# Second feed-forward layer: gate/up pairs as seven products of 256 columns, weight sums on GpSimd, phases of four pairs

### What is the reference?

```python
def swiglu(h, w_in, w_out):
    gate, up = jnp.split(h @ w_in, 2, axis=-1)
    return (jax.nn.silu(gate) * up) @ w_out
...
        h = rmsnorm(x, norm_ffn_g[layer]) * (1.0 + scale_f) + shift_f
        x = x + gate_f * swiglu(h, ffn_w_in[layer], ffn_w_out[layer])
    return rmsnorm(x, final_norm_g)
```

### What was edited?

Layer 2 becomes `Seven(k)`, run by `swiglu_seven`. Phases hold four hidden tiles (4, 4, 4, 4, 4, 2), each followed by eight outs, so there are 48 outs in place of 16 with as many matmuls in all. The first four pairs stay as before ("plain"). For the other 18, gate and up against early and late tokens (256 each), with the rows in a low and a high half, is a 2 x 2 block product, and it is made with seven block products in place of eight. Each is 4 row tiles x 3 terms = 12 matmuls of 256 columns into one of three banks, of which two of the products accumulate on others; ScalarE copies the bank's state between (the snapshots, `snap`), VectorE adds bank and snapshot (`part`).

The left operands of four products are sums of weight blocks (T1 to T4, in scratch), made by GpSimd in `seven_pool`. The right operands are block sums of `h`, made once in plain pairs 1 and 2 by VectorE, ScalarE and GpSimd (`row_sums_*`). So a pair now has seven items to split, of 4 tiles each, in place of two of 8. Items are prepared one step ahead in place of two. In a pair of the seven kind they are spread over ScalarE's and VectorE's lists between the snapshots and parts. A weight chunk is free when its items and all sums are made. Out steps use two banks in place of three.

```diff
+HALF = S // 2
+SEVEN_PER, PLAIN = 4, 4
...
+        for k0 in range(0, KH, SEVEN_PER):
+            kt = min(SEVEN_PER, KH - k0)
+            for j in range(k0, k0 + kt):
+                st = SevenStep("plain" if pairs < PLAIN else "seven", j, j - k0)
+                st.chunks = [k.weights.plan(w_in, i * HID + j * P, P) for i in range(2)]
+                st.base = n
+                if st.kind == "plain":
+                    st.units = [Unit(k, n + i, st.chunks[i]) for i in range(2)]
+                    n += 2
+                else:
+                    n += 4
+                pairs += 1
+                self.steps.append(st)
+                self.order += st.chunks
+            for j in range(KD):
+                st = SevenStep("out", j)
+                st.kt, st.base = kt, n
+                st.chunks = [k.weights.plan(w_out, j * P, P, kt=kt, k0=k0)]
+                n += 1
+                self.steps.append(st)
+                self.order += st.chunks
...
+                made = lambda n: (k.weight_sum.sem, 4 * q + n)
+                total = lambda n: four_tiles(k.scr[4 + n])
+                ready = [ch.ready for ch in st.chunks]
+                for c, (src, mark) in enumerate(((gate[:, 0:4, :], ready[0]), (gate[:, 4:8, :], ready[0]),
+                                                 (total(2), made(2)), (total(1), made(1)), (total(3), made(3)),
+                                                 (total(4), made(4)), (up[:, 4:8, :], ready[1]))):
+                    seq += 1
+                    st.items.append(Item(k, st.base + c // 2, seq, src, mark, c % 2))
+                q += 1
...
+def item_hi_act(k, plan, x):
+    act = k.nc.scalar
+    act.wait_ge(*x.ready)
+    if x.first:
+        act.wait_ge(*plan.done[x.i - 4])
+    act.copy(x.hi, x.src).then_inc(*k.hi.one())
+
+
+def item_lo_dve(k, x):
+    dve = k.nc.vector
+    dve.wait_ge(*k.hi.at(x.seq))
+    dve.tensor_tensor(x.lo, x.src, x.hi.bitcast(F32), ALU.subtract).then_inc(*k.lo.one())
+
+
+def combine_seven_pe(k, x, rows, tokens, bank, start):
+
+    pe = k.nc.tensor
+    pe.wait_ge(*k.lo.at(x.seq))
+    out = bank[:, 0:HALF]
+    for kk in range(4):
+        hi, lo = rows[0][:, kk, tokens], rows[1][:, kk, tokens]
+        pe.matmul(out, x.hi[:, kk, :], hi, start=start and kk == 0, stop=False, skip_group_check=True)
+        pe.matmul(out, x.hi[:, kk, :], lo, start=False, stop=False, skip_group_check=True)
+        mm = pe.matmul(out, x.lo[:, kk, :], hi, start=False, stop=kk == 3, skip_group_check=True)
+    mm.then_inc(*k.combined.one())
...
+        elif st.kind == "seven":
+            q, x = st.q, st.items
+            a, b, c = part_banks(k, q)
+            pe.wait_ge(*k.evacuated.at(PLAIN))
+            if q >= 2:
+                pe.wait_ge(*k.part_read.at(4 * (q - 1)))
+            combine_seven_pe(k, x[0], low, EARLY, a, True)
+            combine_seven_pe(k, x[1], high, EARLY, b, True)
+            plan.done[st.base] = k.combined.last()
+            if q == 0:
+                pe.wait_ge(*k.row_sum_lo.at(8))
+            pe.wait_ge(*k.snapped.at(3 * q + 1))
+            combine_seven_pe(k, x[2], t2, whole, a, False)
+            combine_seven_pe(k, x[3], t1, whole, c, True)
+            plan.done[st.base + 1] = k.combined.last()
+            pe.wait_ge(*k.snapped.at(3 * q + 2))
+            combine_seven_pe(k, x[4], t3, whole, a, False)
+            pe.wait_ge(*k.snapped.at(3 * q + 3))
+            combine_seven_pe(k, x[5], high, LATE, c, False)
+            plan.done[st.base + 2] = k.combined.last()
+            pe.wait_ge(*k.part_read.at(4 * q + 2))
+            combine_seven_pe(k, x[6], t4, whole, a, False)
+            plan.done[st.base + 3] = k.combined.last()
+            pairs += 1
+        else:
+            x, bank = st.items[0], k.bank[6 + outs % 2]
+            if st.j == 0:
+                pe.wait_ge(*k.merged.at(pairs - 1))
+            if outs >= 2:
+                pe.wait_ge(*k.added.at(outs - 1))
+            pe.wait_ge(*k.lo.at(x.seq))
+            for kk in range(st.kt):
+                if st.j == 0 and kk == st.kt - 1:
+                    pe.wait_ge(*k.merged.at(pairs))
...
+def seven_pool(k, plan):
...
+        gate, up = (ch.w for ch in st.chunks)
+        t = [four_tiles(k.scr[5 + n]) for n in range(4)]
+        for ch in st.chunks:
+            pool.wait_ge(*ch.ready)
+        if st.q == 0:
+            pool.wait_ge(*k.row_sum_lo.at(8))
+        else:
+            pool.wait_ge(*k.lo.at(plan.sevens[st.q - 1].items[5].seq))
+        pool.tensor_tensor(t[0], up[:, 0:4, :], up[:, 4:8, :], ALU.add).then_inc(*k.weight_sum.one())
+        pool.wait_ge(*k.weight_sum.last())
+        pool.tensor_tensor(t[1], t[0], gate[:, 0:4, :], ALU.subtract).then_inc(*k.weight_sum.one())
+        pool.tensor_tensor(t[2], gate[:, 0:4, :], up[:, 0:4, :], ALU.subtract).then_inc(*k.weight_sum.one())
+        pool.wait_ge(*k.weight_sum.at(4 * st.q + 2))
+        pool.tensor_tensor(t[3], gate[:, 4:8, :], t[1], ALU.subtract).then_inc(*k.weight_sum.one())
+        st.summed = k.weight_sum.last()
...
+def row_sums_dve(k, h, sums, r):
...
+    dve.tensor_tensor(t1, hi(rows, LATE), hi(rows, EARLY), ALU.subtract).then_inc(*step.one())
+    dve.tensor_tensor(t3, hi(later, LATE), hi(rows, LATE), ALU.subtract).then_inc(*step.one())
+    dve.wait_ge(*step.last())
+    dve.wait_ge(*k.low_sum.at(2 * r + 2))
+    dve.tensor_tensor(t1, t1, y1, ALU.add).then_inc(*k.row_sum.one())
+    dve.tensor_tensor(t3, t3, y3, ALU.add).then_inc(*k.row_sum.one())
...
+    for n, (t, pair) in enumerate(((t1, sums[0]), (t3, sums[2]), (t2, sums[1]), (t4, sums[3]))):
+        dve.wait_ge(*k.row_sum_hi.at(4 * r + n + 1))
+        dve.tensor_tensor(pair[1][:, at, :], t, pair[0][:, at, :].bitcast(F32), ALU.subtract
+                          ).then_inc(*k.row_sum_lo.one())
...
+            snap(1, one, a)
+            for x in behind[0:2]:
+                item_hi_act(k, plan, x)
+            snap(3, two, a)
+            snap(4, five, c)
+            for x in behind[2:6]:
+                item_hi_act(k, plan, x)
+            act.wait_ge(*k.part_read.at(4 * q + 3))
+            act.activation(g[:], g[:], ACT.Silu).then_inc(*k.rooted.one())
+            for x in behind[6:]:
+                item_hi_act(k, plan, x)
+        act.wait_ge(*k.evacuated.at(pairs + 1))
+        if previous and st.slot == 0:
+            act.wait_ge(*previous)
+        act.copy(hid[0][:, st.slot, :], g[:]).then_inc(*k.gained.one())
+        if pairs in (1, 2):
+            row_sums_act(k, sums, pairs - 1)
...
+            part(2, g[:, EARLY], b, one, ALU.add, k.snapped.at(3 * q + 1))
+            for x in behind[0:2]:
+                item_lo_dve(k, x)
+            part(5, last, a, five, ALU.add, k.snapped.at(3 * q + 3))
+            for x in behind[2:4]:
+                item_lo_dve(k, x)
+            part(6, g[:, LATE], c, two, ALU.add, k.snapped.at(3 * q + 2))
+            for x in behind[4:6]:
+                item_lo_dve(k, x)
+            dve.wait_ge(*k.rooted.at(pairs + 1))
+            part(7, g[:, EARLY], a, g[:, EARLY], ALU.mult, None)
+            dve.wait_ge(*k.part_read.at(4 * q + 2))
+            dve.tensor_tensor(g[:, LATE], g[:, LATE], last, ALU.mult).then_inc(*k.evacuated.one())
+            for x in behind[6:]:
+                item_lo_dve(k, x)
+        dve.wait_ge(*k.gained.at(pairs + 1))
+        dve.tensor_tensor(hid[1][:, st.slot, :], g[:], hid[0][:, st.slot, :].bitcast(F32), ALU.subtract
+                          ).then_inc(*k.merged.one())
+        if pairs in (1, 2):
+            row_sums_dve(k, h, sums, pairs - 1)
...
+def seven_freed(k, plan):
+
+    for st in plan.steps:
+        for i, ch in enumerate(st.chunks):
+            if st.kind == "seven":
+                x = st.items[1] if i == 0 else st.items[6]
+                ch.freed = [k.lo.at(x.seq), st.summed]
+            elif st.items:
+                ch.freed = [k.lo.at(st.items[i].seq)]
...
-        second = Swiglu(k, 1)
+        second = Seven(k)
...
-        swiglu(k, second, mod(1, 4), mod(1, 3), lead=before_second)
+        swiglu_seven(k, second, before_second)
```

More of the change, by code:

```diff
@@ L2272, in swiglu_dve, with __init__ @@
             modulated()
+HALF = S // 2
+SEVEN_PER, PLAIN = 4, 4
+class Item:
+    def __init__(self, k, i, seq, src, ready, half=None):
+        self.i, self.seq, self.src, self.ready, self.half = i, seq, src, ready, half
+        self.first = half != 1
+        kt = src.shape[1]
+        a = 4 * half if half else 0
+        self.hi, self.lo = (t[:, a:a + kt, :] for t in k.splits[i % len(k.splits)])
+class SevenStep:
+    def __init__(self, kind, j, slot=0):
+        self.kind, self.j, self.slot, self.units, self.items = kind, j, slot, [], []
@@ new lines, in seven_freed, with swiglu_seven @@
+def seven_freed(k, plan):
+    for st in plan.steps:
+        for i, ch in enumerate(st.chunks):
+            if st.kind == "seven":
[3 more added lines that the diff above has]
```

(21 more changed lines are left out.)

173 lines of the change are left out of this document (added).

### What did one profiled run look like?

The page is one execution under the profiler, slowest core; times in us unless marked ns, Lnnn a source line. Parts: engine busy times, 40 slices in busy tenths (PEclk is TensorE's granted clock), DMA queues, the critical chain, the costliest instruction groups (busy, mean ns, idle before and its releaser), DMA issues. The chain is left out here.

```text
span 2515.9 us, 37893 instructions
## 1 busy us (share of the span) xinstructions
PE 2418.4 (96%) x15435; PEld 1917.8 (76%) x15435; DVE 1241.2 (49%) x2236; ACT 895.5 (36%) x1634; POOL 472.3 (19%) x496
## 2 busy tenths in 40 slices
PE   8999989999899997999999999999899899999998
PEld 6899987688665554787668888886797877888887
DVE  6787854434411111523557666346666645533333
ACT  4544445533211111424654222244424333422222
POOL 5465604000133223200220000030110302100001
PEclk9999989999999998999999999999999999999999
DMA  6354412133489997320026566323012013333322
GB/s 211 126 155 139 159 31 90 35 101 109 168 318 396 416 403 276 115 88 14 26 59 186 180 203 202 98 79 84 27 32 72 3 51 92 101 92 93 108 76 76
DMA packets 315229, 332.68 MB, mean 132 GB/s; under 512 B 20976, under 2 KB 274032, under 8 KB 302768
## 3 DMA queue, kind: packets, MB, share of 16 engines
q1 hardware_dynamic: 292272, 280.66, 34.0%
q0 software_dynamic: 22208, 48.55, 5.6%
q10 hardware_dynamic: 576, 1.05, 0.1%
HBM read 372.13 MB, written 16.78 MB: 155 GB/s over the span
## 5 line engine op out<-in xcount | busy, mean ns | idle before, releaser
L386 DVE TENSOR_TENSOR sb_w_lo<-sb_weights,sb_w_hi 128x1024 fp32r<-128x1024 f32 (+2 forms) x147 | 163.4, 1116 | 283.3 <-ACT sb_w_hi L380 283.0
L535 PE MATMUL bank<-sb_h_hi,sb_w_hi 128*128 128x512 f32 x720 | 287.0, 399 | 2.9 <-DVE sb_w_lo L386 2.9
L537 PE MATMUL bank<-sb_h_hi,sb_w_lo 128*128 128x512 f32 x720 | 281.2, 391 | 0.0
L536 PE MATMUL bank<-sb_h_lo,sb_w_hi 128*128 128x512 f32 x720 | 281.0, 390 | 0.0
L380 ACT CAST sb_w_hi<-sb_weights 128x1024 fp32r<-128x1024 f32 (+2 forms) x148 | 141.7, 959 | 317.0 <-PE bank L537 307.0
L613 POOL TENSOR_TENSOR sb_scratch<-sb_scratch 128x512 f32<-128x512 f32 x30 | 41.1, 1370 | 1009.4 <-ACT sb_scratch L603 1009.0
L445 PE MATMUL bank<-sb_wide,sb_h_hi 128*128 128x512 f32 (+2 forms) x448 | 176.2, 393 | 2.8 <-issue 2.1
L447 PE MATMUL bank<-sb_wide,sb_h_lo 128*128 128x512 f32 (+2 forms) x448 | 169.9, 379 | 0.0
L446 PE MATMUL bank<-sb_wide,sb_h_hi 128*128 128x512 f32 (+2 forms) x448 | 169.9, 379 | 0.0
L535 PEld LDWEIGHTS bank<-sb_h_hi,sb_w_hi 128*128 128x128 f32 x720 | 135.6, 188 | 40.8 <-issue 11.2
L537 PEld LDWEIGHTS bank<-sb_h_hi,sb_w_lo 128*128 128x128 f32 x720 | 135.5, 188 | 29.2
(11 more groups left out here) (657 smaller groups left out, 5396.0 us busy)
## 6 DMA issues: line engine op xcount, KB each, us to landing
sb_weights<-ffn_w_in SPq DMA_DIRECT2D x88, 512.0 KB, 3.8
sb_weights<-w_in SPq DMA_DIRECT2D x52, 512.0 KB, 4.5
sb_xT<-ada_w POOLq DMA_DIRECT2D x24, 1024.0 KB, 6.8
sb_weights<-ada_w SPq DMA_DIRECT2D x24, 1024.0 KB, 5.2
...
sb_weights<-ffn_w_out SPq DMA_DIRECT2D x32, 512.0 KB, 3.7
```

Of the source, the lines that this page charges most:

```text
L386: dve.tensor_tensor(u.lo[:, 0:u.kt, :], u.chunk.w, u.hi[:, 0:u.kt, :].bitcast(F32), ALU.subtract).then_inc(*k.lo.one())
L535: pe.matmul(bank[:], u.hi[:, kk, :], act[0][:, kk, :], start=first and kk == 0, stop=False)
L536: pe.matmul(bank[:], u.hi[:, kk, :], act[1][:, kk, :], start=False, stop=False)
L537: mm = pe.matmul(bank[:], u.lo[:, kk, :], act[0][:, kk, :], start=False, stop=last and kk == u.kt - 1)
```

### How fast was the old version?

| | us |
|---|---|
| Runs of the kernel | 2509.59, 2510.04, 2518.65 (median 2510.04) |
| The profiled execution | 2517.14 |
| Its span | 2515.9 |
| Mean granted clock | 0.986 of full |

### What happened to the run time?

Change in run time: +0.82%.

| | before | changed |
|---|---|---|
| median of 6 runs each, same chip | 2517.03 us (2509.59 to 2518.81) | 2535.97 us (2528.90 to 2543.90) |
| profiled execution, and its span | 2517.14, 2515.9 us | 2532.90, 2531.4 us |

The ratio of the two is 1.0082, with a 95% interval from 1.0063 to 1.0101. So the change made the kernel slower by 0.8%. The forecast had 19.7 us more, also 0.8%; the medians differ by 18.9, and 2536 us lies within the range. The working behind it is another matter, and this part is about that.

What follows compares the result with a forecast made beforehand. The prediction took TensorE's gapless matmul stream as the bound, with VectorE setting the pace after the change; 11.4 + 3.4 + 2.1 + 0.5 + 2.3 = 19.7 us more gave 2530 us, range 2500 to 2546.

Steps and rivals of the forecast that it cites:

- the term of the four phases: Four full phases, each with its out 0: +2.85 us a phase with clock loss, +11.4 us for four.
- 256 columns at 0.120 us: TensorE in the seven-product pairs: each 256-column matmul takes 0.120 us, so a pair takes 10.08 us instead of 10.88.
- Turns between VectorE and GpSimd: Seven-product pairs: VectorE instructions with two SBUF operands and GpSimd sums exclude each other, some 4.35 us of turns a pair.
- the gap in B: Second pair of a full phase: TensorE waits 3.2 us for the snapshot behind the late hidden cast; last phase 2.3.
- One phase of four pairs: Pairs A to D, first to fourth, and out 0: 45.2 us against 43.5, +1.7 us before clock loss.
- Half clock in every phase: TensorE after the second pair's stall: 3.4 us at half speed, counted as 1.15 us a full phase, 0.9 in the last.
- Its outs: Last phase's outs of 6 matmuls, 1.36 us: folds and remainders take turns with the residual add between, +2.1 us.
- Plain pairs: Row sums put 12 VectorE instructions after pairs 1 and 2: 1.3 us before pair 3, 0.9 at out 0's remainder, +2.3.
- Out 0: First out of a phase: its covering rows are shorter than the hidden tile's tail, 0.5 us stall, 1.8 in last phase.
- The tail: After the last out: the 1.28 us table load, hidden before under a 30-matmul out, now reaches the tail, +0.5 us.
- Rival without collisions: Seven-product pairs: sums fall where VectorE idles, pairs keep 10.08 us, -7.2 us, about 2503 us; chance 0.24.

Runs made afterwards that it cites:

- e3: Changed kernel without GpSimd's four weight sums a pair, four products reading plain blocks instead: every pair 10.08 us without a gap, four phases 161.2 us.
- e12: Kernel with all repairs together, plus out weights two ahead in every phase and phases of 4, 4, 4, 4, 3, 3: 2505.23 us, ratio 0.9967 to the kernel before.

### Why was the forecast right, and which steps failed?

- **Direction and size: right, the size by luck.** It stood at 19.7 us more, and 21.6 came by stages; the term of the four phases is 6.3 too large and that of the last outs 7.4 too small, and they cancel.
- **256 columns at 0.120 us: right.** Inside a product the starts are 120 ns apart, and the pairs without a stall take 10.08 us, in e3 for whole phases. The two cases that leaned on 0.111 and 0.133 are out.
- **Turns between VectorE and GpSimd: right, and shown** by e3. Sums up to 1.75, remainders up to 1.8. From the gap in B to the one in C VectorE was busy 10.58 of 10.77 us, over nine tenths as forecast.
- **"One phase of four pairs": right chain, too long.** The forecast ended the fourth remainder in A at 11.85 us and the sixth at 13.45; they end at 10.89 and 12.43. VectorE lost one turn less than I counted, so the gap in B is 2.02 and the one in C 0.44, not 3.2 and 1.0.
- **Half clock in every phase: wrong.** It came in two of four, behind gaps of 2.0 and 2.15 us, and not in the last phase, where the gap in B was 1.04, not 2.3. I had tied it to a gap like the 2.89 of the earlier trace rows; the gaps were nearer to the 2.07 there. The kernel before also has a gap of 2.16 us with half clock behind it, which the earlier trace rows does not show, so half clock could be expected near 2.1 us too:

```profile
1790.62:1792.78 2.16, 0.00 (x0) 0.03 (x1) 1.08 (x2) 1.35 (x4) 0.00 (x0) 1.00 0.00 0
1793.31:1796.73 3.42, 3.42 (x41) 2.94 (x42) 1.40 (x4) 1.76 (x3) 0.01 (x1) 0.50 0.00 0
```

- **"Its outs": the step that failed most.** I summed fold, remainder and residual as turns, 1.7 for 6 outs, and took no wait between them. Which cast stands behind which square in ScalarE's order would have closed the circle on paper. By the starts in the timeline it is 1.22 from remainder to residual add, 0.77 to the square, 0.54 to the cast, 0.42 to the next remainder: 2.95. In the kernel before, an out of 30 matmuls, 6.8 us, lay over the same circle.
- **"Plain pairs": half of it missed**, a turn for each of two row sums and the half clock behind the gap.
- **Out 0: near.** 0.5 forecast, 0.56 measured; 1.8 and 1.60 in the last phase.
- **The tail: near, for another reason.** 0.5 forecast for the table load, 0.8 measured; but the norm's first matmul waits for the last fold, to 2519.18, and the squares behind the load end at 2519.91, before the matmuls that read them start (2520.17).
- **Rival without collisions: refuted as it stood**, since they happen; yet e3 and e12 show its arithmetic, pairs of 10.08.
